# One score of the next batch placed between the second turn and the first product with the values

### What is the reference?

```python
def diff_attn(q, k, v, lam):      # 4 heads, two maps each, 32 dims; values 64 wide
    ...
        s = jnp.einsum('bhaqd,bhakd->bhaqk', qi, k).astype(F32) * scale
        p = jax.nn.softmax(s, axis=-1)
        w = (p[:, :, 0] - lam * p[:, :, 1]).astype(v.dtype)
        return jnp.einsum('bhqk,bhkd->bhqd', w, v)

def na_latent(q, k, v, kc, vc, rpb):   # 4 heads, one map each, 64 dims; bias and window
    ...
        p = jax.nn.softmax(jnp.concatenate([s_loc..., s_ctx], axis=-1), axis=-1)
        return (jnp.einsum(... p[..., :nloc] ..., vw)
                + jnp.einsum('bhqc,bhcd->bhqd', p[..., nloc:], vc))
```

### Which lines change?

The first score of batch i+1 (map 3, into bank 5) is issued inside `weigh(i)`, behind the second turn and a wait for the four exponentials of batch i. The other three stay behind the last product. The scores of batch 0 stay together. It applies to 8 of 9 batches in each of the two layers.

```diff
-                        def scores(i):
+                        def scores(i, maps):
                             t, kind = BATCHES[i]
-                            for m in (3, 2, 1, 0):
+                            for m in maps:
                                 q, k = aps_of(BATCHES[i])[m]
                                 if m == 0 and i:
                                     pe.wait_ge(S["pv_ev"], i)
                                 mm = pe.matmul(PS[:, 2 + m, 0:k.shape[1]], q, k, start=True, stop=True)
-                            mm.then_inc(S["sc_mm"], 1)
+                                if m == 0:
+                                    mm.then_inc(S["sc_mm"], 1)
...
                             for j in range(nm_):
                                 if j + 1 < nm_:
                                     turn(j + 1)
+                                if j == 0 and i + 1 < len(BATCHES):
+                                    pe.wait_ge(S["ex_ready"], 4 * i + 4)
+                                    scores(i + 1, (3,))
                                 product(j)
...
                             if 0 <= b + 1 < len(BATCHES):
-                                scores(b + 1)
+                                scores(b + 1, (2, 1, 0) if b >= 0 else (3, 2, 1, 0))
```

### Where does the old version spend its time?

The page is one execution under the profiler, slowest core; times in us unless marked ns, Lnnn a source line. Parts: engine busy times, 40 slices in busy tenths (PEclk is TensorE's granted clock), DMA queues, the critical chain, the costliest instruction groups (busy, mean ns, idle before and its releaser), DMA issues. The chain is left out here.

```text
span 1321.9 us, 16365 instructions
## 1 busy us (share of the span) xinstructions
PE 1233.2 (93%) x6112; PEld 598.7 (45%) x6112; DVE 567.3 (43%) x1270; ACT 297.0 (22%) x664; POOL 130.4 (10%) x127
## 2 busy tenths in 40 slices
PE   4999999989979999999998998998979999999996
PEld 1543344456454444444444444556636444444443
DVE  0242313347655344444452442335655444444444
ACT  1301212342131111211213113234212111211120
POOL 0003100022010000000001130003211000000000
PEclk8999899999989999999998999998999999999999
DMA  9887654640059999999976321111006999999996
GB/s 385 326 328 278 232 209 164 230 153 16 1 195 414 407 420 421 425 421 422 416 268 254 123 84 60 64 64 64 17 12 277 410 420 423 422 423 422 424 381 244
DMA packets 50529, 354.27 MB, mean 268 GB/s; under 512 B 7934, under 2 KB 8830, under 8 KB 22286
## 3 DMA queue, kind: packets, MB, share of 16 engines
q1 hardware_dynamic: 42450, 332.85, 62.6%
q0 software_dynamic: 7712, 19.94, 4.2%
q10 hardware_dynamic: 290, 0.44, 0.1%
HBM read 353.69 MB, written 6.86 MB: 273 GB/s over the span
## 5 line engine op out<-in xcount | busy, mean ns | idle before, releaser
L820 PE MATMUL PS<-ringA,hT 128*128 128x512 f32 x672 | 301.7, 604 | 0.3 <-PE PS L820 0.3
L1696 PE MATMUL PS<-raw,tokB 128*32 128x512 f32 (+1 forms) x1472 | 240.8, 594 | 1.5 <-DMA raw<-in_w_up 1.4
L820 PEld LDWEIGHTS PS<-ringA,hT 128*128 128x128 f32 x672 | 126.3, 192 | 167.2 <-issue 166.8
L1981 DVE TENSOR_TENSOR acc<-acc,PS 128x512 f32<-128x512 f32 x192 | 123.3, 683 | 127.6 <-PE PS L1663 123.1
L1696 PEld LDWEIGHTS PS<-raw,tokB 128*32 128x32 f32 (+1 forms) x1472 | 72.4, 123 | 153.9 <-issue 149.1
L1702 PE MATMUL PS<-rawd,ringB 128*32 128x512 f32 (+1 forms) x736 | 125.8, 607 | 0.5 <-ACT ringB L1579 0.5
L1522 POOL DMA_INDIRECT tokB<-h_rows,idxi x38 | 37.9, 996 | 552.9 <-DVEq L1902 475.6
L1663 PE MATMUL PS<-yh,PTb 128*128 128x512 f32 x192 | 88.7, 462 | 0.2
L1991 DVE SCALAR_TENSOR_TENSOR ringB<-PS,gs,ringB 128x256 f32<-128x256 f32 x34 | 16.4, 484 | 148.2 <-ACT ringB L1576 148.2
L1584 ACT ACTIVATE yh<-PS 128x1024 fp32r<-128x1024 f32 x34 | 34.8, 1023 | 195.0 <-PE PS L1663 185.8
L1663 PE MATMUL PS<-yl,PTb 128*128 128x512 f32 x192 | 76.0, 396 | 0.0
(11 more groups left out here) (325 smaller groups left out, 1403.2 us busy)
## 6 DMA issues: line engine op xcount, KB each, us to landing
raw<-in_w_up SPq DMA_DIRECT2D x64, 2048.0 KB, 16.5
rawd<-in_w_down SPq DMA_DIRECT2D x64, 1024.0 KB, 15.2
late<-in_w_ada SPq DMA_DIRECT2D x30, 1024.0 KB, 6.7
ringA<-in_w_in SPq DMA_DIRECT2D x28, 1024.0 KB, 7.0
raw<-in_w_up SPq DMA_DIRECT2D x32, 512.0 KB, 9.8
gate<-in_w_ada SPq DMA_DIRECT2D x10, 1024.0 KB
wide<-in_w_ada SPq DMA_DIRECT2D x4, 2048.0 KB, 15.8
ringA<-in_w_out SPq DMA_DIRECT2D x8, 1024.0 KB, 4.9
```

The source lines that it names most:

```text
L820: mm = pe.matmul(PS[:, proj_bank(u), :], hT[:, k, t * P:(t + 1) * P], ring[:, s, c * 512:(c + 1) * 512], start=(k == 0), stop=(k == 7))
L1696: mm = pe.matmul(PS[rows, 0, :], hTe[:, k, rows], raw[:, b, i, k, :], start=(k == 0), stop=(k == KC - 1))
L1981: return dve.tensor_tensor(at, at, PS[:, 6 + half, :], ALU.add)
```

### What were the times without the change?

| what | value |
|---|---|
| median of 3 runs | 1324.19 us (1321.82 to 1324.83) |
| profiled execution: time / span | 1323.91 us / 1321.9 us |
| mean granted TensorE clock | 0.972 |
| TensorE busy (matmul) | 1233.2 us, 93% of the span |
| VectorE busy | 567.3 us, 43% |
| ScalarE busy | 297.0 us, 22% |
| GpSimd busy | 130.4 us, 10% |

### What was predicted before the run?

TensorE was taken as the limit, busy 86.05 of 92.00 us in layer 1's attention stretch. Four moves at 0.33 us, one at 0.1 and three at 0 gave 1.4 us a layer: 1324.2 - 2.8 = 1321.4 us, range 1319.3 to 1324.3.

### What happened to the run time?

Change in run time: +0.48%.

The changed kernel is slower. Over 22 runs of each kernel the ratio to the kernel before is 1.0048, 95% interval [1.0036, 1.0059], about 6.3 us; the medians are 1326.36 us and 1319.80 us (the 1324.19 us shown ahead of the prediction were the median of its first three runs). In a second comparison of the same two kernels (12 and 35 runs) it was 1.0027 [1.0012, 1.0042], about 3.6 us.

What follows compares the result with a forecast made beforehand.

Steps and rivals of the forecast that it cites:

- its time, a quarter of the 1.36 us of four scores, about 0.32 us, fits into the gap: Between second turn and first product: the moved score fills TensorE's idle gap of 0.34 us while ScalarE copies the turned map.
- Nothing new is waited for and the third of a microsecond is won: Behind a differential batch's last product: two scores outlast VectorE's copy, so each of four 384-wide moves a layer gains 0.33 us.
- Nothing counted at neighbourhood batches: Behind neighbourhood batches: score 0 already waits about 0.2 us and would wait longer, so three moves a layer gain 0.
- 128 columns: 0.1 us won: One move a layer of a 128-wide score: gain estimated at a third of a 384-wide one, 0.1 us.
- The wait for the four exponentials costs nothing: In front of the moved score: ScalarE made the needed exponentials before its copy of the turned map, so waiting costs 0.
- The gain, or loss, of the stage reaches the end: After the attention stretch: later work waits for the stage's last batch, so the 2.8 us gain should reach the end.
- The clock as the way to a slower kernel: Layer 1's stretch: denser work brings clock 0.94, TensorE's 86 us grow about 5.5 us, kernel 1326.9 us; slower had 0.08.

### Why was the prediction wrong?

**The main cause.** A score (the matmul that makes one attention map) has only 32 or 64 rows. One of 384 columns was taken out of a block of four that overlap in different rows of TensorE's array, and put where it runs alone, in front of the product of a finished map with the values. Alone it holds TensorE for 0.84 us; the idle time it was to fill was 0.33 to 0.51 us. The first product of the 12 moves of that length therefore comes 0.25 to 0.44 us late, 4.0 us in all. The block behind the last product is not shorter for it: in a block with 32 rows a map between two differential batches, the last score starts only when VectorE has copied the products out, 0.45 us into the block, and takes 0.84 us from there, 1.29 us with three scores and with four. With the score left out altogether the kernel took 1.0003 times the time before, with only 128 of its columns moved 0.9998, with all of it moved 1.0048 and in a second comparison 1.0027. Taken at the same granted clock, the kernel with the whole score moved was 4.3 us over the kernel before (give or take 0.9), the one without the score 0.1 us, and the one with 128 columns moved 0.0 us.

In the profiled executions another 1.6 us is one projection unit of the second layer that ran partly at the lower clock in all three traces of the changed kernel, and in no trace of the four kernels closest to it. The 4.0 us alone lie in the second comparison's interval (1.6 to 5.5 us) and below the first's (4.7 to 7.8 us); with the unit it is 5.6 us, in the first's and just above the second's. Whether the unit is what the first comparison has more is not shown.

**The step that failed: "its time, a quarter of the 1.36 us of four scores, about 0.32 us, fits into the gap".** The four scores don't run one after the other. The rows before the change gave it away: a projection unit streams 16 records of 512 columns in 7.13 us, 0.45 us each, so a record of 384 columns takes 0.33 us, and the eight records of a block 2.7 us one after the other. The row said 1.36 us, half of that, so scores must overlap. With all scores put into the same rows a block took 2.77 us. The price of one alone could have been worked out from this: two records, 0.67 us, and more than the gap. Measured it was 0.84 us, of which about 0.2 us came with a score of 128 columns as well. The rule is in the Trainium skill as well, in "TensorE: Matmul & The Clock Gate": Part 3 on packing small matmuls says that products in different row groups run concurrently, and the row on small-K matmuls in the table of "Why this matters for your kernels" that a single one with 32 rows takes as long as one with 128. The traces agree with both: records with 32 rows that run one after the other in the same rows start 0.32 us apart, as full-height ones of that width would (0.33 us). The page's 3.07 times for four tiles of 512 columns can't be held against these f32 scores: 2.77 to 1.29 us is 2.1 times, but 0.45 us of the 1.29 us are the wait for VectorE's copy.

**"Nothing new is waited for and the third of a microsecond is won" behind a differential batch.** The term was -0.33 us for eight moves and measured 0. The first half was right and did not help: the last score had waited for VectorE's copy already with four scores in the block. Its load started 0.06 us behind the copy (857.38 and 857.32 us) in the kernel before, and just as far behind it with the score left out (856.77 and 856.71 us). The forecast had two scores run for 0.65 us, past the end of the copy; they run at once and are under way before it ends. (In the blocks with 64 rows a map, score 0 also shares its rows with score 2, which stayed; they took 1.49 us before and 1.48 us after.)

**Nothing counted at neighbourhood batches.** Right for the block behind: 1.56 us before and after. But the wait there did not grow, as the forecast had it (0.35 and 0.36 us), since the score taken away had run beside the others. And the price in front, 0.26 to 0.27 us at four such moves, was left out, since the score was thought to fit.

**128 columns: 0.1 us won.** Measured 0 where it was counted. Alone they hold TensorE for about 0.42 us, and behind nothing gets shorter.

**The wait for the four exponentials costs nothing.** Right: with 128 columns moved this wait is there too, and the product came 1.32 us behind the first turn as before. The product had waited for the same four in the kernel before.

**The gain, or loss, of the stage reaches the end.** It held within what can be read: late products and the slow unit add 3.6 us over the second layer's stretch, and the changed execution falls back by 3.7 us there (1.9 us ahead at 820.92, 1.8 us behind at 904.73 us of the kernel before).

**The clock as the way to a slower kernel.** It was named with the wrong size and place. The mean granted clock did not fall (0.9743 against 0.9746), and the second layer's stretch did not go to 0.94; one unit in it fell to 0.81 for 8.9 us. That this branch ended at 1326.9 us, near the measured 1326.36 us, is luck: it added 5.5 us to a base of 1324.2 us, the median of three runs, where that of 22 is 1319.80 us.

### What carries over to other kernels?

Before a small matmul is moved into a gap, compare its block's time with the pace of full-height records of the same width: where the block is faster than that pace, its members overlap, and one of them costs its full length elsewhere and is worth next to nothing where it was. Look too at when the last member starts, also inside a merged row: here it had waited for a copy all along, so nothing in front of it counted. Gaps are filled by work that is alone already, or by a piece cut to the gap: 128 of 384 columns fitted and cost nothing, though they won nothing either. What is to shorten a block has to take away its last member's wait or length, not one of its overlapped ones.

### What did the runs show of the hardware that was not expected?

- Four f32 scores of 384 columns in different groups of 32 rows held TensorE for 1.29 us, three the same 1.29 us, one alone 0.84 us, and four in the same rows 2.77 us. In both the 1.29 us score 0 started 0.45 us late, behind VectorE's copy.
- One score of 128 columns alone delays a full-height record by about 0.42 us (170.43 to 170.85 in the first layer of the changed kernel, 811.67 to 812.09 in the second), where its two records at the pace of the projection would need 0.22 us. One of 384 columns has the same 0.2 us on top of its records. "TensorEngine Tiling (Array Packing)" of the Trainium skill, Key Properties, says that changing the tiling mode drains TensorE. Half of the 0.2 us lies in front of the next full-height record, where such a drain would be; the other half lies between the first two records of the score, between which the mode stays. No run here shows what either half is.
- A busy TensorE can still be granted less of the clock: 0.81 over one unit behind batch 4 in all three traces of the changed kernel, though its first layer had 7.13 us for the same unit, and with the scores of a batch in the same rows 0.92 over the whole stretch, where the kernel before had 1.00. With the moved score made a second time in its old block neither was seen. This was only observed; its cause is open.
